# A two-layer recurrent encoder on one core: the second score level's decay moved up, the stream products on tiles of the array

## The edit

The second score level is done in pieces around the first one: VectorE does `sub(1)` behind `sub(0)`, then the first half product of both levels (keys in HGRN2, queries in GLA), then the HGRN2 queries, the second half product of level 0, the diagonal sums, and the second half product of level 1. ScalarE does level 1's exponentials right behind level 0's, ahead of the query sigmoids or key copies.

The streams' outputs use tiles of 32 columns of the array: `qz` has 32 columns for each stream, in which the streams of a pair take 16 each, and a pair's output goes to its own 32 partitions. The streams' states use tiles of 64 rows (HGRN2) or 32 rows (GLA): `vz` has 512 columns in all, and its rows of one part of the token tile meet the same rows of `kt`. One signal, `kvd_pe`, follows all of them. In GLA they come after the first chunk of the gate projection and wait for the whole chain; ScalarE no longer waits for them there. `vz` has a place of its own.

```diff
@@ setup @@
+        own_part = {dv: place(f"own_part{dv}", [P, 512 // dv, 1], F32) for dv in (DV_H, DV_G)}
...
-            t["vz"] = place(f"{n}_vz", [P, STREAMS, dv], F32, work + 4 * T * 4)
...
-            t["qz"] = place(f"{n}_qz", [P, STREAMS, P], F32)
+            t["vz"] = place(f"{n}_vz", [P, 512 // dv, dv], F32)
+            t["qz"] = place(f"{n}_qz", [P, STREAMS, 32], F32)
@@ TensorE @@
-                    for s in range(STREAMS):
-                        last = nc.tensor.matmul(bank[7][:, 0:dv], tile["qz"][:, s, :], tile["s0"][:, s, :],
-                                                start=False, stop=(s == STREAMS - 1))
+                    for r in range(2):
+                        for j in range(4):
+                            last = nc.tensor.matmul(bank[7][32 * j:32 * (j + 1), 0:dv], tile["qz"][:, 2 * j + r, :],
+                                                    tile["s0"][:, 2 * j + r, :], start=False, stop=(r == 1),
+                                                    tile_position=(0, 32 * j))
                     last.then_inc(S["odec_pe"].sem, 1)
+
+                def stream_states(p):
+
                     wait("vz", p, 1)
+                    if n == "g":
+                        wait("chain", p, PT)
+                    rows = P // npj
                     for jb, b in zip(range(npj), (3, 4) if n == "h" else (5, 6, 3, 4)):
-                        if n == "g":
-                            wait("chain", p, (jb + 1) * per_job)
-                        last = nc.tensor.matmul(bank[b][:, :], tile["kt"][:, PT, :],
-                                                tile["vz"][:, :, :].rearrange("p s v -> p (s v)")[:, jb * 512:(jb + 1) * 512],
-                                                start=True, stop=True)
-                        last.then_inc(S["kvd_pe"].sem, 1)
+                        part = slice(jb * rows, (jb + 1) * rows)
+                        last = nc.tensor.matmul(bank[b][:, :], tile["kt"][part, PT, :],
+                                                tile["vz"][part, :, :].rearrange("p s v -> p (s v)"),
+                                                start=True, stop=True, tile_position=(jb * rows, 0))
+                    last.then_inc(S["kvd_pe"].sem, 1)
+
+                if not first and (n == "h" or last_):
+                    stream_states(i - 1)
...
+                        if c == 0 and not first:
+                            stream_states(i - 1)
...
-                        wait("s0new", p, STREAMS)
+                        wait("s0new", p, 2 * per_job)
@@ ScalarE, HGRN2 and GLA @@
                         level(0)
+                        level(1)
...
-                        if not first:
-                            wait("kvd_pe", i - 1, S["kvd_pe"].per)
                         wait("bcol", i, 1)
...
                 for t in range(NL - 1):
-                    level(t + 1)
+                    if t > 0:
+                        level(t + 1)
                     take_vg(t)
@@ VectorE @@
                     sub(0)
+                    sub(1)
+                    one, other = K["first"], K["second"]
+                    if n == "g":
+                        wait("q_ready", i, 3)
+                    for x in range(2):
+                        wait("exp", i, x + 1)
+                        decay(x, one)
                     if n == "h":
...
+                        wait("q_ready", i, 3)
+                    else:
+                        wait("k_ready", i, 1)
+                    decay(0, other).then_inc(S["lvl"].sem, 1)
                 if not first:
                     add_diagonal(K, i - 1)
                 if not last_:
-                    sub(1)
+                    decay(1, other).then_inc(S["lvl"].sem, 1)
...
-                for s in range(STREAMS):
-                    last = V.tensor_copy(tile["qz"][:, s, s * STREAM_T:(s + 1) * STREAM_T],
-                                         tile["qh"][:, PROMPT + s * STREAM_T:PROMPT + (s + 1) * STREAM_T])
+                of_pair = tile["qh"][:, PROMPT:T].rearrange("p (j r w) -> p j r w", r=2, w=STREAM_T)
+                to_pair = tile["qz"][:, :, :].rearrange("p (j r) w -> p j r w", r=2)
+                for r in range(2):
+                    last = V.tensor_copy(to_pair[:, :, r, r * STREAM_T:(r + 1) * STREAM_T], of_pair[:, :, r, :])
...
-                wait("kt_pe", p, 3)
-                v8 = tile["v"][:, PT, :].unsqueeze(1).to_broadcast([P, STREAMS, dv])
-                own = own_stream[:, :].unsqueeze(2).to_broadcast([P, STREAMS, dv])
+                v8 = tile["v"][:, PT, :].unsqueeze(1).to_broadcast([P, per_job, dv])
+                own = own_part[dv][:, :, :].to_broadcast([P, per_job, dv])
                 V.tensor_tensor(tile["vz"][:, :, :], v8, own, ALU.mult).then_inc(S["vz"].sem, 1)
...
-                    if x == 0:
-                        wait("kvd_pe", p, jb + 1)
+                    if s == 0:
+                        wait("kvd_pe", p, 1)
```

More of the change, by code:

```diff
@@ L297, in attention_signals @@
                 kh=1, kt_pe=3, kt=3, dots_pe=1, dots=1, vz=1, kvp_pe=npj, chain=PT, odec_pe=1,
-                kvd_pe=npj, s0new=STREAMS, o_pe=npj, o_add=NT, squares=NT, rms=1, rstd=1, gated_o=1, final=1,
+                kvd_pe=1, s0new=STREAMS, o_pe=npj, o_add=NT, squares=NT, rms=1, rstd=1, gated_o=1, final=1,
                 gated=2 if n == "h" else 1, vg_pe=NT, vg=NT, forget=2,
@@ L1369, in sub, with decay, both @@
                                         ALU.subtract).then_inc(S["sub"].sem, 1)
-                    def decay(x):
+                    def decay(x, part):
                         m, c = LEVELS[x], tile["c0"] if x % 2 == 0 else tile["c1"]
-                        v = blocks(c, m, level_tokens(x))
-                        if x == 0:
[L1375 to L1378, removed]
+                        side = slice(0, m) if part == "k" else slice(m, 2 * m)
+                        v, src = blocks(c, m, level_tokens(x)), blocks(tile[part], m, level_tokens(x))
+                        return V.tensor_tensor(v[:, :, side], v[:, :, side], src[:, :, side], ALU.mult)
+                    def both(x):
                         wait("exp", i, x + 1)
-                        V.tensor_tensor(v[:, :, 0:m], v[:, :, 0:m], blocks(tile["k"], m, level_tokens(x))[:, :, 0:m], ALU.mult)
-                        V.tensor_tensor(v[:, :, m:2 * m], v[:, :, m:2 * m], blocks(tile["q"], m, level_tokens(x))[:, :, m:2 * m],
-                                        ALU.mult).then_inc(S["lvl"].sem, 1)
+                        decay(x, "k")
+                        decay(x, "q").then_inc(S["lvl"].sem, 1)
                     def place_scores(x):
@@ L1403, in attention @@
                                             ).then_inc(S["q_ready"].sem, 1)
-                    decay(0)
+                        wait("q_ready", i, 3)
+                    else:
+                        wait("k_ready", i, 1)
+                    decay(0, other).then_inc(S["lvl"].sem, 1)
                 if not first:
@@ L1413, in attention @@
                     return
-                decay(1)
                 for x in range(2, NL):
@@ L1417, in attention @@
                     place_scores(x - 2)
-                    decay(x)
+                    both(x)
                 wait("lvl_pe", i, NL - 1)
@@ L1688, in _ @@
             V.tensor_copy(keep[:, :], keep_f32[:, :])
+            for dv in (DV_H, DV_G):
+                V.reduce_sum(own_part[dv][:, :, :], own_stream[:, :].rearrange("p (j r) -> p r j", r=512 // dv), AX.X)
             h = att["h"]
```

## The program it belongs to

```python
"""Per-token recurrence S_t = diag(exp(logf_t)) S_{t-1} + k_t v_t^T, o_t = S_t^T q_t"""
scores = jnp.einsum('bhtd,bhsd,bhtsd->bhts', qc, kc, decay)
o = (jnp.einsum('bhts,bhsv->bhtv', scores, vc)
     + jnp.einsum('bhtd,bhdv->bhtv', qc * jnp.exp(b), S))
S_new = (jnp.exp(b_last)[..., None] * S
         + jnp.einsum('bhsd,bhsv->bhdv', kc * jnp.exp(b_last[:, :, None, :] - b), vc))
```

## The kernel as it stood

| | |
|---|---|
| runs | 3088.50, 3089.18, 3097.56 us; median 3089.18 |
| the profiled execution | 3094.78 us, its span 3092.9 us, mean granted TensorE clock 0.988 |
| busy in the span | PE 97%, PEld 90%, DVE 55%, ACT 22%, POOL 33% |
| the chain that ended last | PE 89%, DVE 5%, ACT 2%, issue 2% |
| HGRN2 mixer | from about 52 to 682 us, some 81 us a head |
| GLA mixer | from about 1683 to 2133 us, some 111 us a head |

### One profiled run, no edit

How to read it: one execution, slowest core, us unless ns; L and a number is a source line. 1 busy time by engine, 2 the same in 40 slices (tenths; PEclk the granted TensorE clock), 3 DMA queues, 4 the chain that set the end, 5 groups by cost and what they waited for, 6 DMA issues and landing times.

```text
span 3092.9 us, 42638 instructions
## 1 busy us (share of the span) xinstructions
PE 2995.9 (97%) x17108; PEld 2780.6 (90%) x17108; DVE 1707.4 (55%) x2425; ACT 690.6 (22%) x1314; POOL 1009.3 (33%) x428
## 2 busy tenths in 40 slices
PE   6999999999999999999999999998999999999998
PEld 6999999987899999999987888887899999999997
DVE  3677777776654444444445565555755444444446
ACT  2333333342111111111123233233111111111112
POOL 3122222222143333333334233215034333333324
PEclk9999999999999999999999999999999999999999
DMA  3111111113111111111112112003111111111102
GB/s 121 43 37 33 42 35 35 41 42 112 38 59 42 41 41 41 41 41 41 49 60 98 37 45 70 27 29 122 40 55 42 48 41 41 41 45 43 41 28 91
DMA packets 193002, 155.82 MB, mean 50 GB/s; under 512 B 10252, under 2 KB 176204, under 8 KB 192844
## 3 DMA queue, kind: packets, MB, share of 16 engines
q1 hardware_dynamic: 192920, 154.64, 16.2%
HBM read 135.34 MB, written 19.28 MB: 50 GB/s over the span
## 4 chain that ended last, share of the span: by engine, by line
PE 89%; DVE 5%; ACT 2%; issue 2%; POOL 1%; DMA 1%; POOLq 0%; SPq 0%; ACTq 0%; DVEq 0%
PE bank L684 26%; PE bank L686 26%; PE bank L685 26%; PE bank L858 5%; PE bank L716 1%; PE bank L771 1%; DVE h_c L1381 1%; PE bank L779 1%; PE bank L786 1%; PE bank L763 1%; DVE stats L1299 1%; PE bank L706 1%; DVE xt_lo L1293 0%; PE bank L823 0%; ACT xt_hi L1031 0%
## 5 line engine op out<-in xcount | busy, mean ns | idle before, releaser
L623 POOL TENSOR_TENSOR ring_hi<-ring_raw,ones 128x1024 fp32r<-128x1024 f32 x197 | 440.6, 2237 | 1957.2 <-DMA ring_raw<-in_ffn_w_up 736.7
L684 PE MATMUL bank<-xt_hi,ring_hi 128*128 128x384 f32 (+1 forms) x2712 | 913.9, 337 | 8.9 <-DVE xt_lo L1287 5.8
L685 PE MATMUL bank<-xt_lo,ring_hi 128*128 128x384 f32 (+1 forms) x2712 | 909.6, 335 | 0.0
L686 PE MATMUL bank<-xt_hi,ring_lo 128*128 128x384 f32 (+1 forms) x2712 | 909.6, 335 | 0.0
L684 PEld LDWEIGHTS bank<-xt_hi,ring_hi 128*128 128x128 f32 (+1 forms) x2712 | 509.4, 188 | 17.4 <-DVE xt_lo L1287 7.1
L685 PEld LDWEIGHTS bank<-xt_lo,ring_hi 128*128 128x128 f32 (+1 forms) x2712 | 509.6, 188 | 4.4 <-issue 1.7
L686 PEld LDWEIGHTS bank<-xt_hi,ring_lo 128*128 128x128 f32 (+1 forms) x2712 | 509.4, 188 | 1.9
L626 POOL TENSOR_TENSOR ring_lo<-ring_raw,ring_hi 128x1024 fp32r<-128x1024 f32 x197 | 504.1, 2559 | 15.5
L684 PE MATMUL bank<-ring_hi,xt_hi 128*128 128x256 f32 (+1 forms) x1152 | 401.3, 348 | 6.4 <-POOL ring_lo L626 6.4
L686 PE MATMUL bank<-ring_hi,xt_lo 128*128 128x256 f32 (+1 forms) x1152 | 391.1, 339 | 0.0
L685 PE MATMUL bank<-ring_lo,xt_hi 128*128 128x256 f32 (+1 forms) x1152 | 390.9, 339 | 0.0
(11 more groups left out here) (176 smaller groups left out, 3158.4 us busy)
## 6 DMA issues: line engine op xcount, KB each, us to landing
ring_raw<-in_ffn_w_up SPq DMA_DIRECT2D x88, 512.0 KB, 3.9
ring_raw<-in_ffn_w_down SPq DMA_DIRECT2D x44, 512.0 KB, 4.0
ring_raw<-in_hgrn_w_in SPq DMA_DIRECT2D x16, 512.0 KB, 5.1
tm<-in_x_prompt SPq DMA_DIRECT2D x16, 512.0 KB, 6.3
ring_raw<-in_hgrn_w_in SPq DMA_DIRECT2D x32, 256.0 KB, 3.7
ring_raw<-in_gla_w_in SPq DMA_DIRECT2D x32, 256.0 KB, 4.5
x_scratch<-tm SPq DMA_DIRECT2D x9, 512.0 KB, 2.6
tm<-x_scratch SPq DMA_DIRECT2D x9, 512.0 KB, 3.4
```

The costliest lines, as they stand in the source:

```text
L623: nc.gpsimd.tensor_tensor(ring_hi[slot][:, 0:width], ring_raw[slot][:, 0:width], ones[:, :].to_broadcast([P, width]), ALU.mult).then_inc(u ...
L684: nc.tensor.matmul(dst, w_hi, x_hi, start=start, stop=False)
L685: nc.tensor.matmul(dst, w_hi, x_lo, start=False, stop=False)
L686: return nc.tensor.matmul(dst, w_lo, x_hi, start=False, stop=stop)
```

## Measured

| | before | after |
|---|---|---|
| median of four runs, us | 3090.53 | 3035.83 |
| lowest and highest, us | 3088.50, 3097.56 | 3034.78, 3038.20 |
| span of the profiled execution, us | 3092.9 | 3033.9 |

What follows compares the result with a forecast made beforehand. TensorE, busy 97% of the span, bounds the kernel. Savings of 36.2 - 7.2 - 1.1 + 14.7 = 42.6 us from 3094.8 give 3052, or 3047 against the median of 3089.2; range 3027 to 3067.

Steps and rivals of the forecast that it cites:

- Level 1: HGRN2 heads: moving level 1 ahead of the query sigmoids removes TensorE's waits and slow clock, 36.2 us saved.
- its 3.8: HGRN2 head 7: level 0 keeps one POOL hold under the query projection's end, saving 2.17 + 1.6 us.
- The new stall: HGRN2 heads 1 to 6: levels 2 or 3 late, 1.2 us a head, 7.2 in sum, no clock loss.
- rival (c): HGRN2 heads 1 to 6: POOL goes early, level 2 waits 1.9 plus 1.6 slow clock; 3061 us; chance 0.12.
- GLA's head 0: TensorE's wait for POOL's splits grows from 6.38 to 7.4 us by one more subtraction: 1.1 us lost.
- Tiles: Stream outputs and states: partial overlap saves 9.8 in HGRN2, 8.5 in GLA, less 3.6: net 14.7 us.
- 2n records take the time of n+1: Stream products: in-order starts let only the next tile's first record run beside a tile's second; 18.3 us gained.
- rival (a): Stream products: tiles overlap fully, 29.9 us saved instead of 14.7; 3032 us; chance 0.18.
- (b): Stream products: tiles don't overlap, 3.6 us lost on array shape changes; 3065 us; chance 0.14.
- (e): Stream products: every change of tile drains the array, 64 us in place of 18.3 gained; 3129 us; chance 0.04.
- (d): Stream products: loads of column tiles are not hidden, 27 us more; 3074 us; chance 0.06.
- The moved state update: GLA: state products behind the first gate chunk wait for the chain, covered if outputs plus chunk exceed about 1 us.

Runs made afterwards that it cites:

- before_held: The kernel before, with POOL splitting the first units of heads 1 to 7 only after the previous head's seven levels left VectorE: 3051.72 us, ratio 0.9872.
- levels_only: The kernel before with only the new order of the first two levels on VectorE and ScalarE: 3058.46 us, ratio 0.9892.
- pool_late: The changed kernel with POOL splitting a head's (and the output projection's) first units only after the previous head's seven levels left VectorE: 3025.14 us, ratio 0.9781.
- tiles_only: The changed kernel with the old order of the levels, keeping tiles and moved state products: 3069.55 us, ratio 0.9926 against before.
- one_tile: The changed kernel with all eight products of the stream outputs on the first column tile: 3052.34 us, ratio 0.9875 against before.
- states_back: The changed kernel with GLA's stream states ahead of the gate projection again, in all GLA passes: 3036.03 us, ratio 0.9820 against before.
- chain_first: The changed kernel with VectorE's vz and chain ahead of the three early transposed tiles in each layer's last pass: 3024.32 us, ratio 0.9781 against before.
- together_2: The kernel of together, with the output projection's first splits in head 7 no longer held: 3010.51 us, ratio 0.9739 against before.
- together: The changed kernel with POOL's splits held, the last passes' chain ahead of early tiles, and first value tiles waiting per weight unit: 3015.81 us, ratio 0.9752.

## Review

### Why the prediction was right, and where it was off

**Level 1.** Right in place and size, and before_held bears out the cause that the prediction named, POOL's splits beside VectorE's products. The sum 36.2 - 7.2 = 29.0 stands against 29.6 for the levels alone, and 2.2 more from the shorter wait ahead of level 0 of head 0. Per head 3.26 + 1.64 - 1.2 = 3.7 was forecast and 81.2 - 77.5 = 3.7 measured. Head 7 gave its 3.8 in levels_only; head 0 gave 5.9 (2.2 before level 0, 3.7 behind) instead of 3.7.

**The new stall.** 1.2 us a head was forecast, 1.12 measured, at level 2. Its way was that of rival (c): POOL won its turn ahead of the gate product, not behind it. So the size came out right by another way than the forecast's, which is luck in part. Rival (c)'s price failed, 1.12 instead of 1.9 and no slow clock. pool_late shows that POOL is the cause.

**GLA's head 0.** The wait is 7.1, forecast 7.4. But it is 5.6 in levels_only, which has the extra subtraction too, and 4.5 in tiles_only, which hasn't; how POOL and VectorE alternate there moves it as much as the edit does, and that 7.4 came so near is luck. (One subtraction takes 1.22 us alone, in pool_late, not 1.1.)

**Tiles: the term that was mis-sized.** Forecast +14.7; measured 10.7 + 14.2 = 24.9 by the marks, which is 10 of the 11 us by which the time was missed. The medians give the tiles less, 22.1 (tiles_only) or 22.6 (from levels_only to after), and the levels 33.2, where 36.2 - 7.2 - 1.1 = 27.9 was forecast; each is known to some 5 us, so the tiles' share of the miss is 7 to 10 us. The step that failed is "only the first of the next tile goes beside it, so 2n records take the time of n+1". The two shapes meant 1.01 and 1.94 us for the outputs and 1.32 and 2.2 for the states; measured were 0.57, 1.00, 1.06 and 0.96 (the first GLA pass, 1751.81 to 1752.77, where nothing is mixed in). This is the bound from above, rival (a), all tiles side by side (0.45, 0.86, 0.88 and 0.88), plus 0.1 to 0.2 us for each group, about what the prediction charged for a change of shape. Rival (a)'s time, 3032, was yet too low by 4, since two gains didn't reach the end: the last pass of each layer waits for VectorE all the same, and head 7 got a wait of 0.86 before level 0. The rivals against tiles fell: (b) and (e) with the 0.57, (d) with one_tile.

**The moved state update.** Costed at nothing in the middle passes, and states_back agrees. In the last GLA pass the prediction gave no gain; it didn't see that the whole-chain wait grows there from 1.8 to 5.9 us, paid back for the most part by shorter outputs and by waiting for half of the sums only: from the product with `a` (line 777 before, 779 after) to the output projection it is 19.8 us before (2113.14 to 2132.95) and 20.6 after (2056.35 to 2076.97). chain_first shows what that wait was still worth.

**Still open.** Whether together_2's 5 us over together are more than noise, and why before_held gained 41 where 34 was expected. Part of the latter lies in stretches that its edit doesn't touch (1.5 us before level 0 of head 0, 3.5 in GLA); the wait on POOL in GLA's head 0 alone ranges from 0.8 to 7.2 us over these kernels.

### What to carry to other kernels

When products of VectorE are late and GpSimd works beside them, first ask whether GpSimd's work can wait: three lines that held it until the last level had left gave at least as much here as reordering the levels, and with them the reordering was worth little or nothing. Small products that fill a part of the array are worth putting on tiles side by side: here equal work on each tile took about the time of one tile's share, in either order of the calls. A signal that joins several waits into one was free here only where something covered it; look at the first and the last pass, where the cover is missing.

### What the runs showed of the hardware

Four column tiles took 16 records in 0.57 us where one tile took 1.86, and in either order of the calls. Tiles of different shape ran together too: a gate chunk of 16 rows and a state product of 32 rows started 0.01 us apart (1757.96 and 1757.97 in one_tile). A VectorE product of 0.69 us took 2.87 beside POOL's splits. Behind stalls of 3.26 us TensorE's granted clock was at 0.50 in head 2 and at 1.00 in head 3 of the same trace; behind the new stalls of 1.1 us it stayed at 1.00.
